# Attention in units of 256 queries by a head pair, with two key tiles to a step and one accumulator bank to a unit

## What was changed

A unit becomes 256 queries by a head pair, so there are 64 units instead of 32; a step becomes two key tiles, so a unit has 9 steps and the number of steps stays 576. The score matmuls of a step are four of 64x256 instead of two of 64x512. The exponential keeps its shape. The eight value matmuls of a step keep theirs, but all eight go to one bank, 4 or 5 by the unit's number, and the steps are issued two to a block without exception. VectorE reads out 64 units of half the size, and 64 transposed units of half the size are copied. Two index functions are new.

```diff
--- before.py
+++ after.py
@@ -30,11 +30,12 @@
 UB = NKT // 2
 NKP = NKT // 2
-NU = 32
-NB = NU * UB
-NSTEP = 2 * NB
+NU = 64
+NSTEP = NU * UB
+NB = NSTEP // 2
 SEMS = """const scond scbc tabk tabq ac acd modp sq ln rs xn xT hTe hTd mod kps vps ve qps hsq hw hred had hr hrT hrTe
  hrTq kln krs qra qrs fps fe fs ff ch che gx gxe pq pqe pp ppd px pxd ar arh ard
  qk exp av ave rp turn attn m0 m1 m2 m3 t0 t2 d1 d3 mt
@@ -75,26 +76,28 @@
     return 8 + 4 * ((i % 8) // 4) + i % 4, (i - 16) // 8
-def q_ready(qb, c):
+def unit(u):
+    qb, i = divmod(u, 16)
+    return qb, 4 * (i // 8) + i % 4, (i % 8) // 4
+def q_ready(u):
+    qb, c, half = unit(u)
     if qb < 2:
-        return 8 * qb + (4 if c < 4 else 8)
-    return 16 + 4 * (qb - 1) + (0 if c < 4 else 8)
+        return 8 * qb + (c // 4) * 4 + 2 * half + 2
+    return 16 + 4 * (qb - 2) + (c // 4) * 8 + 2 * half + 2
+def last_products(u):
+    return (UB * (u + 1) + 2) // 2
 def av_steps(b):
-    u, j = divmod(b, UB)
-    if j == 0:
-        kts = [-3, -2, -1] if u else []
-    elif j == 1:
-        kts = []
-    elif j == 2:
-        kts = [0, 1, 2]
-    else:
-        kts = [2 * j - 3, 2 * j - 2]
-    return [u * NKT + kt for kt in kts]
+    return [n for n in (2 * b - 3, 2 * b - 2) if 0 <= n < NSTEP]
 def plan():
@@ -121,7 +124,7 @@
     size = dict(q=2, f=2, ac=1, ar=2, pq=1, pp=1, m0=2, m1=2, m2=2, m3=1)
     shorts = []
     for u in range(NU):
-        shorts.append((UB * (u + 1) + 2, "turn", u))
+        shorts.append((last_products(u) + 1, "turn", u))
     slots = [[] for _ in range(NB)]
     end = {}
     bank = 0
@@ -155,16 +158,16 @@
     for i in range(4, 30):
         assert end["qt", i] < end["q", i + 2] + 3, i
     for u in range(NU):
-        if q_ready(u // 8, u % 8) > 4:
-            assert max(end["qt", i] for i in range(4, q_ready(u // 8, u % 8))) + 1 < UB * u - 1, u
+        if q_ready(u) > 4:
+            assert max(end["qt", i] for i in range(4, q_ready(u))) + 1 < UB * u // 2 - 1, u
     for fg in range(4):
         last = max([end["ch", fg * 4 + a] for a in range(4)] + [end["gx", fg]])
         assert last + 1 < min(end["pq", fg * 2], end["pp", fg * 2]), (fg, last, end["pq", fg * 2])
     assert max(end["px", fg] for fg in range(4)) < min(end["q", 16], end["m0", 0])
     for tb in range(3):
-        assert end["m0", tb * 8] > end["turn", tb * 8 + 7] + 1
+        assert end["m0", tb * 8] > end["turn", tb * 16 + 15] + 1
     left = [s[1:] for s in shorts]
-    assert not longs and left == [("turn", 31)], (longs[:4], left)
+    assert not longs and left in ([("turn", 63)], []), (longs[:4], left)
     return slots, end
@@ -279,8 +282,8 @@
     PT2 = [sb(96 + 4 * i, BF16, (2048,)) for i in range(4)]
     alt = sb(123.5, BF16, (512,), 0, 1)
     GX = sb(124.5, BF16, (4, 128), 0, 1)
-    rr = [sb(127 + i / 16, F32, (8,)) for i in range(2)]
-    att = [sb(121.5 + i, BF16, (512,)) for i in range(2)]
+    rr = [sb(127 + i / 16, F32, (4,)) for i in range(2)]
+    att = [sb(122.25 + i / 2, BF16, (256,)) for i in range(2)]
     attnT = [sb(127.5 + 8 * i, BF16, (8, 512)) for i in range(4)]
     FA = sb(159.5, BF16, (4, 4, 512))
     YT = sb(159.5, BF16, (4, 2048))
@@ -362,9 +365,9 @@
     def per_head(v):
         return v.unsqueeze(2).to_broadcast([128, 8, 64])
-    def read_pairs():
-        return PS[:, 2048:3072].rearrange("p (h x) -> p h x", h=2)[:, :, 0:260].rearrange("p h (t c) -> p h t c", c=65)
+    def by_pair(v):
+        return v.rearrange("p (h t c) -> p h t c", h=2, c=65)
     def q_turned(i):
         return (s["hrTe"], NKP + i + 1) if i < 4 else (s["hrTq"], i - 3)
@@ -483,39 +486,40 @@
             leave(b, q_turned(i))
         def qk(n):
-            u, kt = divmod(n, NKT)
-            qb, c = divmod(u, 8)
+            u, j = divmod(n, UB)
+            qb, c, half = unit(u)
             p, b0 = c // 4, (n % 2) * 2
-            for i in (3, q_ready(qb, c) - 1):
+            for i in (3, q_ready(u) - 1):
                 w.wait_ge(*q_turned(i))
             if n >= 2:
                 w.wait_ge(s["exp"], n - 1)
             else:
                 take(b0)
                 take(b0 + 1)
-            for hh in range(2):
-                ins = h.matmul(bank(b0 + hh), lhsT=kT[hh * 64:(hh + 1) * 64, p, kt * 128:kt * 128 + 128],
-                               rhs=qT[hh * 64:(hh + 1) * 64, qb, c, :], start=True, stop=True)
+            for a in range(2):
+                for hh in range(2):
+                    ins = h.matmul(bank(b0 + hh)[:, a * 256:a * 256 + 256],
+                                   lhsT=kT[hh * 64:(hh + 1) * 64, p, (2 * j + a) * 128:(2 * j + a) * 128 + 128],
+                                   rhs=qT[hh * 64:(hh + 1) * 64, qb, c, half * 256:half * 256 + 256], start=True, stop=True)
             ins.then_inc(s["qk"], 1)
         def av(n):
-            u, kt = divmod(n, NKT)
-            p = (u % 8) // 4
+            u, j = divmod(n, UB)
+            p = unit(u)[1] // 4
             w.wait_ge(s["exp"], n + 1)
-            w.wait_ge(s["ve"], kt // 2 + 1)
-            if kt == 0:
-                take(4)
-                take(5)
-            for hh in range(2):
-                if kt == 0:
-                    h.matmul(bank(4 + hh)[:, 0:260], lhsT=zeros, rhs=kT[:, 0, 0:260], start=True, stop=False)
-                for t in range(4):
-                    ins = h.matmul(bank(4 + hh)[:, t * 65:t * 65 + 65], lhsT=PT(n)[:, hh * 512 + t * 128:hh * 512 + t * 128 + 128],
-                                   rhs=V[:, kt, 2 * p + hh, 0:65], start=False, stop=kt == NKT - 1 and t == 3)
+            w.wait_ge(s["ve"], j + 1)
+            b = 4 + u % 2
+            if j == 0:
+                take(b)
+                h.matmul(bank(b)[:, 0:260], lhsT=zeros, rhs=kT[:, 0, 0:260], start=True, stop=False)
+            for a in range(2):
+                for g in range(4):
+                    c0 = (g // 2) * 512 + a * 256 + (g % 2) * 128
+                    ins = h.matmul(bank(b)[:, g * 65:g * 65 + 65], lhsT=PT(n)[:, c0:c0 + 128],
+                                   rhs=V[:, 2 * j + a, 2 * p + g // 2, 0:65], start=False, stop=j == UB - 1 and a == 1 and g == 3)
             ins.then_inc(s["av"], 1)
-            if kt == NKT - 1:
-                for hh in range(2):
-                    leave(4 + hh, (s["ave"], u + 1))
+            if j == UB - 1:
+                leave(b, (s["ave"], u + 1))
         def f_mm(i, b, part):
             fg, tb = divmod(i, 4)
@@ -592,7 +596,7 @@
             if half == 0:
                 w.wait_ge(r["d_wm"][place_], 16 * mix_turn(i)[0] + 16)
                 if part == 1:
-                    w.wait_ge(s["attn"], 8 * tb + 8)
+                    w.wait_ge(s["attn"], 16 * tb + 16)
                 if part == 3:
                     w.wait_ge(s["ppd"], 8)
                     w.wait_ge(s["pxd"], 4)
@@ -612,7 +616,7 @@
         def turn_values(u, b):
             w.wait_ge(s["ave"], u + 1)
             take(b)
-            for t in range(4):
+            for t in range(2):
                 ins = h.transpose(out=bank_bf(b)[:, t * 128:(t + 1) * 128], in_=att[u % 2][:, t * 128:(t + 1) * 128], identity=ident)
             ins.then_inc(s["turn"], 1)
             leave(b, (s["attn"], u + 1))
@@ -681,7 +685,7 @@
                 qk(2 * b + 3)
             for kind, i, part, nparts, bk in SLOTS[b]:
                 fill(kind, i, part, nparts, bk)
-        for n in av_steps(NB):
+        for n in range(NSTEP - 3, NSTEP):
             av(n)
         w.wait_ge(s["exp"], NSTEP)
@@ -695,7 +699,7 @@
             for part in (0, 2, 3):
                 mix_all(part, j)
             if j == 1:
-                turn_values(31, 4)
+                turn_values(63, 4)
         for j in range(3):
             mix_all(1, j)
         for j in range(3, 8):
@@ -848,7 +852,7 @@
                 w.wait_ge(s["mt"], i)
             elif i >= 24:
                 w.wait_ge(s["mt"], 24 if i < 27 else i - 2)
-                w.wait_ge(s["attn"], 31)
+                w.wait_ge(s["attn"], 63)
             h.activation(out=out, in_=bank(b), func=AF.Tanh, scale=0.5, bias=bgate[:, jb:jb + 1]).then_inc(sem, 1)
         def read_out(kind, i, b):
@@ -1076,9 +1080,10 @@
         def turned_values(u, b):
             w.wait_ge(s["turn"], u + 1)
-            if u == 16:
+            if u == 32:
                 w.wait_ge(s["m1"], 6)
-            copy(attnT[u // 8][:, u % 8, :], bank_bf(b)[:, 0:512]).then_inc(s["attn"], 1)
+            qb, c, half = unit(u)
+            copy(attnT[qb][:, c, half * 256:half * 256 + 256], bank_bf(b)[:, 0:256]).then_inc(s["attn"], 1)
         def gate_fourier(i, b):
             w.wait_ge(s["m3"], i + 1)
@@ -1131,15 +1136,15 @@
                 gate_attention(i, b)
         def read_values(u):
-            sums, pairs = rr[u % 2].rearrange("p (h t) -> p h t", h=2), read_pairs()
-            w.wait_ge(s["av"], NKT * u + NKT)
+            sums, pairs = rr[u % 2].rearrange("p (h t) -> p h t", h=2), by_pair(bank(4 + u % 2)[:, 0:260])
```

(12 more changed lines are left out.)

## The computation

```python
D_MODEL, BATCH, SEQ, CTX_LEN = 1024, 8, 2048, 256
HEAD_DIM, N_HEADS, N_KV_HEADS, GROUP = 64, 16, 4, 4

def reference(x, c, ctx, c_ctx, ...):
    sh_m, sc_m, gt_m, sh_f, sc_f, gt_f = adaln(c[:, None, :], w_ada, b_ada)
    h_c = modulate(rms_norm(ctx, g_norm_mix), csh_m, csc_m)
    kc, vc = jnp.split(h_c @ w_in[:, Q_W:V_END], 2, axis=-1)
    kc, vc = rms_norm(to_heads(kc, 4), g_k), to_heads(vc, 4)
    h_x = modulate(rms_norm(x, g_norm_mix), sh_m, sc_m)
    qx, kx, vx, fx, glx = split_in_proj(h_x @ w_in)
    qx = apply_rope(rms_norm(to_heads(qx, 16), g_q), cos, sin)
    kx = apply_rope(rms_norm(to_heads(kx, 4), g_k), cos, sin)
    k_all = jnp.concatenate([kc, kx], axis=1)            # 2304 keys
    v_all = jnp.concatenate([vc, to_heads(vx, 4)], axis=1)
    attn_x = blocked_attention(qx, k_all, v_all)         # softmax(q k^T / 8) v, 4 query heads per key head
    g_attn, g_four = jnp.split(jax.nn.sigmoid(glx + b_gate), 2, axis=-1)
    merged = g_attn * (attn_x @ w_attn_proj) + g_four * (fourier_mix(fx) @ w_fourier_proj)
    x = x + gt_m * (merged @ w_o)
    x = x + gt_f * swiglu(modulate(rms_norm(x, g_norm_ffn), sh_f, sc_f), w_gate_up, w_down)
    return rms_norm(x, g_final)
```

## The kernel as it stood

| | before |
|---|---|
| median of 3 runs | 1420.67 us (1419.52 to 1442.86) |
| profiled execution, time | 1420.27 us |
| its span, slowest core | 1418.7 us (cores 1410.3 to 1418.7) |
| TensorE (PE) busy | 1303.2 us, 92%, 10768 matmuls |
| weight loads (PEld) busy | 647.7 us, 46% |
| ScalarE (ACT) busy | 798.7 us, 56% |
| VectorE (DVE) busy | 516.2 us, 36% |
| granted clock of TensorE, by core | 0.98 to 0.986 |
| bytes moved by DMA | 116.45 MB, mean 82 GB/s |

### Its profile

How to read it: one execution, slowest core, us unless ns; L and a number is a source line. 1 busy time by engine, 2 the same in 40 slices (tenths; PEclk the granted TensorE clock), 3 DMA queues, 4 the chain that set the end, 5 groups by cost and what they waited for, 6 DMA issues and landing times.

```text
span 1418.7 us, 28169 instructions; the slowest of 8 cores (1410.3 to 1418.7 us)
## 1 busy us (share of the span) xinstructions
PE 1303.2 (92%) x10768; PEld 647.7 (46%) x10768; DVE 516.2 (36%) x883; ACT 798.7 (56%) x993; POOL 126.4 (9%) x187
## 2 busy tenths in 40 slices
PE   1466999989899999999999998999999999999997
PEld 1454455544344544544444443544444444444443
DVE  1477355554233343332122122772121122124343
ACT  4264888878788999999999951673111111111111
POOL 1000111120011121110000000220000000000000
PEclk9988999999999999999999999999999999999998
DMA  8963232310413133233243368663416412023231
GB/s 206 235 118 60 44 75 43 59 62 7 79 27 53 27 53 64 44 54 53 53 79 57 72 117 196 154 217 90 89 30 119 74 31 44 16 76 118 104 119 60
DMA packets 24181, 116.45 MB, mean 82 GB/s; under 512 B 3569, under 2 KB 3698, under 8 KB 19954
## 3 DMA queue, kind: packets, MB, share of 16 engines
q0 software_dynamic: 9072, 65.54, 26.3%
q1 hardware_dynamic: 14978, 49.11, 10.6%
HBM read 163.40 MB, written 16.78 MB: 127 GB/s over the span
## 4 chain that ended last, share of the span: by engine, by line
PE 80%; DMA 7%; DVE 6%; issue 3%; ACT 3%; POOL 1%; SPq 0%; DVEq 0%; ACTq 0%; POOLq 0%
PE PS L417 45%; PE PS L497 11%; PE PS L753 11%; PE PS L513 10%; DVE SB L910 4%; DMA SB<-w_kv 3%; DMA SB<-w_mix 2%; ACT SB L869 2%; DMA x_scratch<-SB 1%; DMA SB<-x 1%; DVE SB L921 1%; PE PS L511 1%; PE PS L481 0%; ACT SB L771 0%; PE PS L616 0%
## 5 line engine op out<-in xcount | busy, mean ns | idle before, releaser
L417 PE MATMUL PS<-SB 128*128 128x512 bf16 (+1 forms) x3328 | 753.4, 376 | 30.7 <-DMA SB<-w_mix 10.4
L869 ACT ACTIVATE SB<-PS 128x1024 bf16<-128x1024 f32 x576 | 561.6, 1025 | 85.1 <-PE PS L497 79.8
L417 PEld LDWEIGHTS PS<-SB 128*128 128x128 bf16 x3328 | 306.1, 99 | 395.2 <-issue 102.7
L910 DVE TENSOR_TENSOR SB<-PS,SB 128x512 f32<-128x512 f32 (+3 forms) x294 | 194.2, 676 | 397.4 <-PE PS L417 251.8
L497 PE MATMUL PS<-SB 64*128 64x512 bf16 x1152 | 225.0, 390 | 6.3 <-ACT SB L869 4.1
L513 PE MATMUL PS<-SB 128*128 128x65 bf16 x4608 | 188.6, 194 | 0.4 <-ACT SB L869 0.4
L900 ACT ACTIVATE SB<-PS 128x512 f32<-128x512 f32 x88 | 52.4, 597 | 241.2 <-PE PS L417 237.2
L513 PEld LDWEIGHTS PS<-SB 128*128 128x128 bf16 x4608 | 160.5, 97 | 52.4 <-issue 51.6
L910 DVE TENSOR_TENSOR SB<-SB 128x512 bf16<-128x512 f32 (+4 forms) x211 | 145.5, 698 | 53.9 <-POOL SB L1230 24.9
L753 PE MATMUL PS<-SB 128*128 128x512 bf16 x704 | 152.1, 379 | 1.0 <-DVE SB L910 1.0
L918 DVE SCALAR_TENSOR_TENSOR SB<-SB,PS 128x512 f32<-128x512 f32 x64 | 44.0, 688 | 219.3 <-PE PS L417 219.3
(11 more groups left out here) (66 smaller groups left out, 344.0 us busy)
## 6 DMA issues: line engine op xcount, KB each, us to landing
SB<-w_mix POOLq DMA_DIRECT2D x32, 896.0 KB, 8.5
SB<-x SPq DMA_DIRECT2D x32, 512.0 KB, 8.3
SB<-w_ada POOLq DMA_DIRECT2D x12, 1024.0 KB, 10.0
SB<-w_gu POOLq DMA_DIRECT2D x11, 1024.0 KB, 8.3
x_scratch<-SB SPq DMA_DIRECT2D x16, 512.0 KB, 6.2
SB<-x_scratch SPq DMA_DIRECT2D x16, 512.0 KB, 3.3
out<-SB SPq DMA_DIRECT2D x16, 512.0 KB, 2.6
SB<-w_dn POOLq DMA_DIRECT2D x2, 2048.0 KB, 21.0
```

The source lines that it names most:

```text
L417: ins = h.matmul(out, lhsT=lhs(k), rhs=rhs(k), start=k == 0, stop=k == n - 1 and not more)
L869: h.activation(out=PT(n), in_=bank((n % 2) * 2, 2), func=AF.Exp, scale=1.0).then_inc(s["exp"], 1)
L910: return h.tensor_tensor(out=out, in0=a, in1=b, op=op)
```

## Timing with the edit

Run time went up by 0.79%.

| | before | after |
|---|---|---|
| runs | 1419.34, 1419.52, 1420.67 us (and 1442.86) | 1431.14, 1430.50 us (and 1616.83, 1630.63) |
| ratio, 95% interval | 1 | 1.0079 (1.0055 to 1.0104) |
| profiled execution | 1420.27 us | 1431.14 us |
| span, slowest core | 1418.7 us | 1429.6 us |
| TensorE busy | 1303.2 us, 92% | 1286.8 us, 90% |

The changed kernel is slower by 0.8%, about 11 us. The runs in brackets are in no comparison: in the two of the changed kernel the four cores of one die ran at a granted clock of 0.81 to 0.84, and 1442.86 us is 1.7% above the fastest run of its kernel.

A forecast was written before the change was run, and what follows sets the result against it. The prediction took TensorE's time per step as the bound: to the time before it added 17 us for the second pairs of score matmuls, less 1 to 2 us for smoother units, giving about 1436 us, range 1412 to 1472 us.

The forecast's parts named there:

- What bounds the kernel: From 430 to 810 us TensorE sets the pace, idling next to nothing, while ScalarE waits 30.2 us for score matmuls.
- The second pair of score matmuls: In each step, the added two 64x256 score matmuls cost TensorE 0.03 us more, 17 us over the kernel.
- The even rhythm returns 1 to 2 us: Around unit ends, evenly issued value matmuls and no wait for accumulator banks give back 1 to 2 us on TensorE.
- the rival: Mostly before 420 us, uneven order costs TensorE and ScalarE more than waits show; free second pairs give 1408 us; no separate chance.
- VectorE off the path: VectorE gets 32 more small read-outs and copies, but at 35% to 58% busy they cost no time.

## Afterwards

### Why the range held although the steps on score matmuls and on VectorE failed

The measured 1431 us lay inside the forecast 1412 to 1472 us, and near its 1436 us; the direction was right. Two of the steps that led there were not.

**Main cause.** The change is slower because it makes TensorE's fill collide with VectorE more often. The 64 smaller units have to be transposed and copied twice as often, and where a block ends a fill, the bank of its transpose is the bank of the next fill. Where the fill that ended was an attention projection, VectorE applied the gate first (two operations of 0.69 us) and copied the transposed values after, and the next projection began 0.76 us late. There are four such places in the kernel before, 3.2 us together, and twelve in the changed kernel, 9.8 us, on each of the eight cores. Waits of the fill for these copies rose from 9.2 us (15 of them) to 14.6 us (21) on the core compared. Letting VectorE copy first, and nothing else, cut them to 3.9 us (5) and took the changed kernel from 1.0079 to 0.9992 of the time before, 12 us. The same edit in the kernel before took off only 4.8 us, so some 7 of the 11 us belong to the collisions that the change added.

**What bounds the kernel: right.** TensorE in the attention stage. All of the loss is there: the stage went from 690.2 to 701.5 us, and what follows it took 585 us in both.

**The second pair of score matmuls: mis-sized, 17 us forecast, under 2 measured.** The prediction saw that a group of two 64x512 matmuls takes 0.32 us to the next work, against 0.24 us for one matmul of 128x512 (a quarter of 0.97 us, which holds such an extra 0.1 us too), and gave 0.03 us more to a step for a second pair of 64x256. With the score matmuls cut in the kernel before, and nothing else, the group went from 0.322 to 0.325 us and the kernel took 1420.12 us, 0.9999 of the time before. The 0.1 us beyond the 512 columns (0.216 us, the distance from one 128x512 matmul to the next) is paid once, when work on 64 rows and work on 128 rows take turns, and not by pair. Value matmuls show the same sum: a group of 16 takes 0.593 us and one of 24 takes 0.836, so each further matmul takes 0.030 us and a group pays 0.107 us once. Between two kinds of work on 128 rows next to nothing is paid: four 128x512 matmuls (4 x 0.216 us of columns) take 0.97 us up to score matmuls, and 0.88 us up to transposes. The Trainium skill says, in TensorEngine Tiling (Array Packing), Key Properties, that changing the tiling mode, and not just the tile, drains the engine; the 0.107 us per group and the 0.003 us per added pair agree with it.

**The even rhythm returns 1 to 2 us: too much, nothing measurable came back.** With the old rhythm put back into the changed kernel the time stayed at 1.0077 of before (1.0079), so the rival, that the uneven order costs more than its waits show and its removal leads to 1408 us, falls too. The even rhythm has 32 more groups of value matmuls, each with its 0.107 us, and saves the blocks with two score groups back to back (0.75 us where two groups apart take 0.65). The banks in turn removed waits of 0.9 us, and a new wait of 1.6 us stands in front of one transpose.

**VectorE off the path: wrong, and this was the step that mattered.** It was judged by its busy share, 35% to 58%. The share did not move much (516.2 to 529.5 us busy in all), but a copy of 0.28 us behind 1.4 us of gating held up the engine that sets the pace. The right question was which bank the next fill takes and what stands ahead of its read-out on VectorE. The trace of before had the answer in four waits of 0.79 us, and the plan of slots, laid out for the new units, has twelve such blocks instead of four. From block 159 to 213 the fill has a period of nine blocks, that of one old unit or two new ones; the one transpose of an old unit falls beside the attention projection's end, and one of the two new ones falls on it every time.

**The forecast was close by luck, because errors offset each other:** 15 us too much for the score matmuls, and about 7 us of collisions left out, with the few microseconds that stay open below and the 1 to 2 us given back.

**What stays open.** The change cost 11.3 us in the stage, and by the steps and by the two reorderings the added collisions are worth some 7. The rest lies mostly in steps 72 to 180 of the 576, which took 152.1 us instead of 146.8 (medians of eight cores, one execution each). There TensorE's granted clock fell from 2.4 to 1.2 GHz more often than before: 0.93 of full speed from 220 to 320 us on the slowest core, 0.97 on the slowest core of the kernel before. From 190 us on, the lower level held for 17 to 20 us in seven cores of the changed kernel and for 3 to 14 us in the cores of the kernel before. In those seven cores the clock fell near 224 and 262 us, where the kernel before kept it, and they took 150.8 to 153.3 us for these steps; the eighth had neither fall and took 147.4 us. So the falls go with 3 to 6 us. What makes the clock fall is not shown. A wait at step 71 that grew from 0.79 to 1.74 us stands ahead of the first fall, and the transpose's new wait of 1.6 us ahead of the second. But both waits were in the eighth core too; and with the old rhythm put back both were there, seven of eight cores had neither fall, and these steps took 146.8 us, though the slowest core took as long as in the changed kernel. With the copies first they took 147.3 us. So part of the 12 us that this order returned in the changed kernel may be clock and not collision: the twelve waits themselves are 9.8 us.

### To carry to other kernels

When PSUM banks are shared by rotation, an engine that is idle half of the time can still hold up the one that sets the pace: look for the read-out that frees the bank taken next, and see what stands ahead of it on its engine. After a change of the number or the period of units, compare the periods of the two patterns that are laid side by side; a collision of 0.8 us that comes back every period is found step by step, not in shares. And order the read-outs of one block by which bank is wanted first.

### What the runs showed of the hardware

Four 64x256 matmuls on two halves of the rows take 0.325 us from their first weight load to the next work, two of 64x512 take 0.322: twice as many matmuls and weight loads for 3 ns. Changing between 64-row and 128-row work costs about 0.107 us at each group of value matmuls, whether it has 16 or 24; from one kind of 128-row work to another (128x512, then 128x128) the change costs some 0.01 us. The profile shows a mean of 390 ns for one 64x512 matmul and 277 ns for one 64x256; neither is what it costs.
